# Bf16 copies of the weights in DRAM, written by DMA during the first batch

**Trace summary.** How to read it: one execution, slowest core, us unless ns; L and a number is a source line. 1 busy time by engine, 2 the same in 40 slices (tenths; PEclk the granted TensorE clock), 3 DMA queues, 4 the chain that set the end, 5 groups by cost and what they waited for, 6 DMA issues and landing times.

```text
span 3021.6 us, 46391 instructions; the slowest of 8 cores (3001.0 to 3021.6 us)
## 1 busy us (share of the span) xinstructions
PE 2921.7 (97%) x16194; PEld 1421.6 (47%) x16194; DVE 1025.4 (34%) x1722; ACT 1288.4 (43%) x2194; POOL 222.5 (7%) x269
## 2 busy tenths in 40 slices
PE   6999999999999999999999999989999999999999
PEld 3555555444444444444445555544444444444444
DVE  3344444223344422122213444442333434221111
ACT  5677776233561432134116777761426514310110
POOL 1000000001000101011100000000010010101110
PEclk9999999999999999999999999999999999999999
DMA  8422220447223889799671212212552229796953
GB/s 172 71 27 24 22 22 1 50 64 85 32 31 43 183 124 137 150 181 145 139 121 22 30 15 22 22 21 29 84 63 29 49 36 205 108 140 141 118 77 104
DMA packets 305327, 237.19 MB, mean 78 GB/s; under 512 B 43050, under 2 KB 275152, under 8 KB 305104
## 3 DMA queue, kind: packets, MB, share of 16 engines
q0 software_dynamic: 236688, 136.35, 38.7%
q1 hardware_dynamic: 67488, 97.54, 11.9%
q10 hardware_dynamic: 928, 0.35, 0.1%
HBM read 328.59 MB, written 33.55 MB: 120 GB/s over the span
## 4 chain that ended last, share of the span: by engine, by line
PE 90%; DMA 5%; ACT 2%; issue 2%; DVE 1%; POOL 0%; ACTq 0%; SPq 0%; DVEq 0%; POOLq 0%
PE bank L897 72%; PE bank_tr L897 6%; PE bank L974 4%; PE bank L957 4%; PE bank L810 3%; DMA out<-xt 1%; DMA W<-w_in 1%; DMA W<-w_ffn_out 1%; DMA out<-Q 1%; PE bank_tr L810 1%; ACT pb L1110 1%; PE bank L982 0%; PE bank L961 0%; ACT tmp L1100 0%; DVE R L1260 0%
## 5 line engine op out<-in xcount | busy, mean ns | idle before, releaser
L897 PE MATMUL bank<-R,W 128*128 128x512 bf16 x4424 | 1047.6, 381 | 24.9 <-DVE VYC L1260 7.5
L897 PEld LDWEIGHTS bank<-R,W 128*128 128x128 bf16 x4424 | 427.2, 98 | 522.0 <-issue 44.9
L1110 ACT ACTIVATE pb<-bank,bias_all,key_scale 128x512 bf16<-128x512 f32 (+3 forms) x640 | 445.0, 712 | 184.3 <-PE bank L957 111.2
L897 PE MATMUL bank<-VYC,W 128*128 128x512 bf16 (+1 forms) x1600 | 363.9, 371 | 0.8 <-DMA W<-w_br_conv 0.8
L897 PE MATMUL bank<-R,VYC 128*128 128x512 bf16 x1472 | 330.0, 380 | 2.0 <-DVE VYC L1373 2.0
L1150 ACT ACTIVATE tmp<-bank 128x512 f32<-128x512 f32 x176 | 104.9, 597 | 479.0 <-PE bank L897 478.7
L1116 ACT ACTIVATE tmp<-bank 128x512 f32<-128x512 f32 x192 | 114.6, 597 | 439.9 <-PE bank L897 437.9
L1373 DVE TENSOR_TENSOR VYC<-bank,tmp 128x512 bf16<-128x512 f32 x176 | 121.6, 691 | 464.6 <-PE bank L897 401.1
L974 PE MATMUL bank<-VYC,pb 128*128 128x129 bf16 x2176 | 227.6, 220 | 15.8 <-ACT pb L1110 14.3
L897 PEld LDWEIGHTS bank<-VYC,W 128*128 128x128 bf16 x1600 | 156.6, 98 | 179.2 <-issue 5.1
L974 PEld LDWEIGHTS bank<-VYC,pb 128*128 128x128 bf16 x2176 | 170.1, 98 | 146.9 <-issue 36.5
(11 more groups left out here) (133 smaller groups left out, 2564.6 us busy)
## 6 DMA issues: line engine op xcount, KB each, us to landing
W<-w_in POOLq DMA_DIRECT2D x62, 512.0 KB, 8.7
xt<-x SPq DMA_DIRECT2D x52, 512.0 KB, 7.9
VYC<-w_ffn_in POOLq DMA_DIRECT2D x46, 512.0 KB, 16.5
W<-w_ffn_in POOLq DMA_DIRECT2D x42, 512.0 KB, 13.6
Q<-out SPq DMA_DIRECT2D x64, 256.0 KB, 3.4
out<-Q SPq DMA_DIRECT2D x64, 256.0 KB, 3.0
W<-w_ffn_out POOLq DMA_DIRECT2D x22, 512.0 KB, 8.0
out<-xt SPq DMA_DIRECT2D x20, 512.0 KB, 8.7
```

The costliest lines, as they stand in the source:

```text
L897: m = nc.tensor.matmul(out, lhsT=l, rhs=r, start=(i == 0), stop=(i == len(pairs) - 1))
L1110: act(out=pbs[place[step]][:, c0:512], in_=bank[place[("qk", k)]][:, c0:512], func=AF.Exp, scale=key_scales(h, j // 4)[:, j % 4:j % 4 + 1] ...
```

**Old kernel.**

- time, median: 3026.63 us
- time of the profiled execution: 3023.17 us
- its span, slowest core (all cores): 3021.6 us (3001.0 to 3021.6)
- TensorE matmul busy (PE): 2921.7 us (97%), 16194 matmuls
- ScalarE (ACT), VectorE (DVE) busy: 1288.4 us (43%), 1025.4 us (34%)
- GpSimd (POOL) busy: 222.5 us (7%)
- DMA queue q0 (the weights, issued by GpSimd): 136.35 MB, 38.7% of 16 engines' span
- DMA queue q1 (x, mem, sums, outputs): 97.54 MB, 11.9%

**Reference program.**

```python
def reference(x, mem, ...):
    h = rms_norm(x, norm1_g)
    z = h @ w_in                                   # (1024 x 10248)
    (cb, cc, cv, fq, fk, fv, xq, ga, gb, gc, ff) = split_cols(z)
    y_conv = short_gated_conv(cb, cc, cv, conv_w, conv_b)          # 3 taps
    log_f = log_sigmoid(ff + fox_f_bias)
    y_fox = forgetting_attention(rms_norm(fq), rms_norm(fk), fv, log_f)  # 8 heads, decay bias, causal
    y_xa = memory_cross_attention(xq, rms_norm(mem), w_mem_kv, ...)      # 4 heads, 256 memory tokens
    merged = (sigmoid(ga) * (y_conv @ w_br_conv)
              + sigmoid(gb) * (y_fox @ w_br_fox)
              + sigmoid(gc) * (y_xa @ w_br_xa))
    x = x + merged @ w_o
    gu = rms_norm(x, norm2_g) @ w_ffn_in           # (1024 x 5632)
    return x + (silu(gu[..., :2816]) * gu[..., 2816:]) @ w_ffn_out
```

**Change tried.** Two sets of bf16 copies are made in DRAM, one 512 KB piece each, by a DMA from DRAM to DRAM that casts. The first set, 34 pieces, is the FFN's weights; GpSimd issues up to four of these casts behind each load of k, q and conv weights in the first batch's attention, from the second piece on. The second set, 64 pieces, is all the other weights, for the second batch; four casts stand behind each load of a gate or branch weight in the first batch's merges, so behind the 16 such loads of the attention's and the conv branch's merges. The FFN's loads of both batches and all others of the second batch then take the copies, 4 KB for a partition in one run, on the same queue, with a wait for all casts of their set. The first batch's other loads stay as they were.

```diff
@@ -406,7 +406,25 @@
             for c in chunks_of(k):
                 opens.setdefault(c, n)
                 closes[c] = n
+
+
+    def cast_key(c):
+
+        if c[0] in ("fg", "fu"):
+            return (c[0], c[3])
+        if c[0] == "fo":
+            return (c[0],) + c[3:]
+        return (c[0],) + c[2:] if c[1] else None
+
     loads = sorted(opens, key=lambda c: (opens[c], chunks_of(steps[opens[c]][1]).index(c)))
+
+    casts = []
+    for c in loads:
+        if cast_key(c) and cast_key(c) not in casts:
+            casts.append(cast_key(c))
+    cast_of = {cast_key(c): c for c in reversed(loads) if cast_key(c)}
+    scratch = {key: nc.dram_tensor("w_" + "_".join(str(x) for x in key), [128, 2048], BF16, kind="Internal").ap()
+               for key in casts}
 
 
 
@@ -574,6 +592,7 @@
         s_x = [semaphore(f"dx{i}") for i in range(5)]
         s_y = [semaphore(f"dy{i}") for i in range(4)]
         s_gt, s_wf = semaphore("dgt"), semaphore("dwf")
+        s_cast = [semaphore("dcast0"), semaphore("dcast1")]
         s_consta, s_constb = semaphore("dconstA"), semaphore("dconstB")
         s_rawcols = semaphore("s_rawcols")
         s_ones, s_ident = semaphore("s_ones"), semaphore("s_ident")
@@ -786,15 +805,39 @@
 
         def pool_program(e):
             e = Engine(e)
-            for n, c in enumerate(loads):
+
+            def cast(keys, s):
+                for key in keys:
+                    kcn, src = chunks[cast_of[key]]
+                    dst = scratch[key][:, 0:kcn * 2048 // (4 if key[0] in ("v", "wo", "mv", "fo") else 8)]
+                    nc.gpsimd.dma_start(out=dst.rearrange("p (a b) -> p a b", a=kcn),
+                                        in_=src.rearrange("(kc p) n -> p kc n", p=128)).then_inc(s, 16)
+
+            ffn = [key for key in casts if key[0] in ("fg", "fu", "fo")]
+            others = [key for key in casts if key not in ffn]
+            ffn_left, others_left = list(ffn), list(others)
+            for c in loads:
                 kcn, src = chunks[c]
                 if w_free[c]:
                     e.wait_ge(*at(*steps[w_free[c][0]]))
-                nc.gpsimd.dma_start(out=chunk_tile(c)[:, 0:kcn, :],
-                                    in_=src.rearrange("(kc p) n -> p kc n", p=128)).then_inc(s_w[w_place[c]], 16)
+                to = chunk_tile(c)[:, 0:kcn, :]
+                if cast_key(c):
+                    first = cast_key(c) in ffn
+                    e.wait_ge(s_cast[0 if first else 1], 16 * len(ffn if first else others))
+                    n = 2048 // (4 if c[0] in ("v", "wo", "mv", "fo") else 8)
+                    src = scratch[cast_key(c)][:, 0:kcn * n].rearrange("p (a b) -> p a b", a=kcn)
+                else:
+                    src = src.rearrange("(kc p) n -> p kc n", p=128)
+                nc.gpsimd.dma_start(out=to, in_=src).then_inc(s_w[w_place[c]], 16)
                 if c == ("v", 0, 1, 1):
                     src = w_in[:, OFF_FF:OFF_FF + 8].rearrange("(kc p) n -> p kc n", p=128)
                     nc.gpsimd.dma_start(out=wf_sb[:], in_=src).then_inc(s_wf, 16)
+                if c[0] in ("k", "q", "cc", "cv", "cb") and c[1] == 0 and c[2]:
+                    cast(ffn_left[:4], s_cast[0])
+                    ffn_left = ffn_left[4:]
+                if c[0] in ("gate", "proj") and c[1] == 0:
+                    cast(others_left[:4], s_cast[1])
+                    others_left = others_left[4:]
             for p in w_count:
                 e.wait_ge(s_w[p], w_count[p])
             e.wait_ge(s_wf, 16)
```

**Outcome.** The kernel now needs 4.0% more time.

The change made the kernel slower. The ratio of the times to those of before is 1.0401, with a 95% interval of 1.037 to 1.0431, so about 3147 us (executions of 3146.82 and 3147.97 us) where 3027 us stood, 121 us more. The median of all its executions, 3296.02 us, and the profiled one, 3179.64 us, are executions in which the cores of one die ran at a lower clock; everything after is therefore read on core 5 of the other die (span 3138.1 us), and set beside core 5 of before (3017.6 us).

The account below looks back on a forecast made before the run. TensorE, busy 97% of the span, was the bound, with the weight queue holding it up in the merges: 3027 + 85 of wait - 12 of lighter loads = 3100 us, put a little higher at 3110 us, between 3055 and 3200.

Parts of the forecast that it names:

- the second set would stall the merges: First batch's merges: 64 casts share the weights' queue, which TensorE can't pass; slower by over 2% was given 0.68.
- the FFN's casts in the attention would cost nothing: First attention: 34 casts fall where the queue is nearly empty and the next loads are far off; cost nothing.
- some 12 us of the waits for weights: Whole kernel: lighter weight loads win only TensorE's weight waits, 11.2 us of them for the FFN's output weights; credited 12 us.
- the wait in the merges: First batch's merges: TensorE waits some 85 us, as the last conv branch weight comes at 852 us instead of 767 us.
- 69 transfers of 4.66 us: Merges' queue from about 530 us: 13 loads, 48 casts and 8 memory loads take 322 us, to about 852 us.
- 767 us, when the last conv branch weight was taken to be needed: Conv merge before the change: that weight's products begin some 28 us before the cross-attention's start at 795 us.
- the 4.66 us reckoned for a load: Weight queue, 520 to 760 us: 116 us of packets for 25 pieces; a cast was priced the same.

**Why the prediction was right in its way and too small.**

**What the loss is.** The kernel is 121 us slower because 64 casts from DRAM to DRAM share one DMA queue with the weights that the first batch's merges need, four ahead of each next load, and TensorE waits for those weights: 121.3 us after, 0.8 us before, in that stage. With the 64 casts and their copies left out and the FFN's copies kept, the kernel took 0.9951 of its old time and the merges (up to the cross-attention's merge) their old 349 us, where they took 488 us with the casts. With the same 64 casts all ahead of one branch weight the ratio rose to 1.0708, with a single wait of 239 us. With them spread, one or two behind a load over merges and FFN, it was 1.0072. No run put the casts on another queue. The 16 DMA engines were themselves full in most of this stage (their packets' times add up to 1.14 of the time from 530 to 753 us and 1.11 from 801 to 886 us), so whether a load waits for its turn in the queue or for the engines' capacity stays open.

**The direction and the mechanism were right; the size of the gain was luck.** The forecast was 3110 us, between 3055 and 3200, and about 3147 us were measured. It was forecast that the second set would stall the merges, that the FFN's casts in the attention would cost nothing, and that lighter loads could win only some 12 us of the waits for weights, which were mostly for the FFN's output weights (11.2 us). The run with the FFN's copies alone shows that the attention's casts cost nothing: its merges begin at 539 us, against 542 us before. It is 15 us faster, near the 12 us credited, but for another reason. On core 5 the stretch from the cross-attention's merge to the FFN's end was 17 us shorter, and only 4.1 us of that are waits for the FFN's output weights. Waits for VectorE and ScalarE make 8.5 us, and TensorE's own busy time, 624.4 instead of 629.0 us, makes the rest.

**The mis-sized term is the wait in the merges: 85 us reckoned, 137 us measured** (the cross-attention began at 797.50 us before and at 934.58 us after). The sum let 69 transfers of 4.66 us run from 530 to 852 us, and set the end against 767 us, when the last conv branch weight was taken to be needed. It fell short in two places. First, it assumed that the last conv branch weight was needed 28 us ahead of the cross-attention, the time of its own products. After it landed, at 886 us, the stage ran for another 48.6 us, since the products and norms of the memory queries are woven into this merge's end. That is 20 us less room than counted. The kernel before has the same order: this weight's products begin at 751.55 us, 46 us ahead of the cross-attention. Second, 69 transfers at 4.66 us in a queue that is never empty would have ended at 852 us, and they ended at 886 us. Of these 34 us, by estimate, some 8 are the price (36.92 MB are 70.4 pieces in 356 us less the idle time below, so 4.8 us each), and some 6 the 1.4 pieces more than counted. Some 21 are the queue's idle time: from 755 to 801 us its packets filled only 55% of the time:

```profile
q0 software_dynamic: 4756, 3.42, 55.0%
```

The loads of the memory's weights then waited for places in W that free only as TensorE goes on, and GpSimd, which issues strictly in order, could issue neither them nor the casts behind them. Then four loads of gate and branch weights and the twelve casts between them were issued within 12 us, and TensorE waited again. That row, and GpSimd's own timeline in this stretch (kernel after; start us, us, operation, idle before and what ended it), show the dry spell and the burst:

```profile
728.78 0.91 POOL L831 DMA_DIRECT2D W<-w_mem_kv  x1 [35.48 <-PE bank L940]
...
777.77 0.74 POOL L831 DMA_DIRECT2D W<-w_mem_kv  x1 [35.30 <-PE bank L940]
...
800.70 0.89 POOL L831 DMA_DIRECT2D W<-w_in  x1 [13.29 <-PE bank L940]
801.58 3.47 POOL L813 DMA_DIRECT2D w_xq<-w_in  x4
804.58 1.35 POOL L831 DMA_DIRECT2D W<-w_br_conv  x1
...
812.30 2.30 POOL L831 DMA_DIRECT2D W<-w_br_conv  x1
```

**A row of before had shown the missing room.** In the kernel before, the load of a conv branch weight already stood in the chain that ended last (712.45 us, 11.34 us from issue to landing, and 0.8 us of wait for it). Its place comes free just in time, so there was no slack at all: any cast ahead of it was a wait. Two runs bear it out. With half the casts the queue had time to spare on average, yet TensorE waited 13.8 us for a conv weight and 11.7 us for a memory weight, and the merges took 29 us more. With the casts spread, one behind each load, one conv weight still came 6.4 us late.

**The order in the queue.** The memory load issued at 728.78 us landed 44.73 us later; the median of the memory's loads was 9.9 us in the same stage before. The Trainium skill, "DMA: Bandwidth & Descriptors", section "Two DMAs through the same engine are not ordered", states that within one queue of a DMA engine descriptors start in order. The trace agrees as far as it goes: this load landed at 773.5 us, behind the four casts issued ahead of it, the last of which landed at about 771 us. It shows landings and not starts, and landings, as the profile has them, are not in strict order: the branch weight issued at 676.78 us landed at 758.4 us, after three of those casts.

**The clock.** The merges' stage had a granted clock of 0.83 of full speed from 540 to 920 us, but TensorE's clock fell to 0.50 (1.2 of 2.4 GHz) while it waited, as from 635 to 646 us. After the first wait the first 16 matmuls took 5.67 us (646.35 to 652.02 us) instead of 3.45, and then it was at full speed again. After each of the seven weight waits the first matmuls lost 1.7 to 2.8 us in this way, some 14 us in all, which with the 121.3 us of waits gives nearly all of the stage's 138 us. The Trainium skill, "TensorE: Matmul & The Clock Gate", section "HAM oscillation — how this bites in real kernels", describes waits for DMA that send the array back to half clock; the trace agrees.

**The second batch won nothing, and the first batch's FFN gained by something else than forecast.** With lighter loads everywhere the second batch took 1477.3 us, against 1478.3 us before: TensorE had waited there only 3.4 us for weights that were copied. The gain of 16 us lies in the first batch, from its cross-attention's merge to its FFN's end. There the DMA share fell from 0.81 to 0.52, and rows that TensorE's work hangs on landed sooner on the other queue. The next lines are of the kernel before (990 to 1470 us; the last column is the median us from issue to landing):

```profile
Q<-out SPq DMA_DIRECT2D x22, 256.0 KB, 5.8
out<-xt SPq DMA_DIRECT2D x10, 512.0 KB, 8.3
```

With the FFN's copies alone the same rows took 3.8 and 5.9 us. That they compete with the weights for the DMA engines is argued from these times, not shown by a run of its own.

**What to carry to other kernels.**

Before work is put on a queue, ask of each load behind it how long it may take from its issue to its use, and not whether the queue has time to spare in the stage: a load whose place comes free just in time has no room even for one transfer, and an issuing engine that goes in order lets the queue run dry just when it could catch up. Copies are worth making only where TensorE loses time to DMA, be it to weights or to other rows that land late; here the FFN's 34, cast in a stage whose loads are issued early, gave 15 us, and 64 more gave 1 us at the price of 138.

**What the runs showed that was not expected.**

Casting into DRAM took not much more than the 4.66 us reckoned for a load, even back to back on all 8 cores. It was 4.6 us a piece in the first attention (100 to 300 us: 22.77 MB, 43.4 pieces, in 200 us), 4.8 us in the merges with the idle time taken off, and 5.3 us where all 64 casts were issued in one block. These are times by the clock; the 4.66 us were packet time, and by that measure the first attention's pieces took 5.2 us (a share of 112.7% of 200 us), as the times of packets that overlap add up to more than the clock's.

GpSimd itself stood still when many transfers were outstanding. In the kernel after it paused for 18 to 27 us before a cast, with no event in the profile that would have held it:

```profile
590.29 0.84 POOL L813 DMA_DIRECT2D w_gate_fox<-w_in  x1 [18.15 <-issue]
622.17 0.84 POOL L813 DMA_DIRECT2D w_gate_conv<-w_in  x1 [26.74 <-issue]
```

With all 64 casts in one block the pauses were 66 to 81 us. So a cast can delay the issue of a load and not only its turn: the merges' first memory weight was issued at 649.54 us, against 621.67 us before. What held GpSimd is not shown.

Casts cost other queues too. With the casts spread over the FFN, 512 KB stores of the other queue took 8.8 us to land, instead of 5.9 with the FFN's copies alone, and more was lost than the FFN's copies had won: that stretch took 666 us, against 631 us with them alone and 648 us before. The Trainium skill, "DMA: Bandwidth & Descriptors", section "Issuing engines are not separate DMA queues", says that the DMAs of all issuing engines run on the same 16 DMA engines and interleave; the trace agrees.
